# Moving the hand-over from routing to the first expert tile in a two-layer diffusion block with a 64-expert mixture

## The chip, the cores and the metric

The kernel runs on one core of one Trainium2 chip, and the metric is device time in microseconds (us). The engines named below are TensorE (PE; its weight loads are shown apart as PEld), VectorE (DVE), ScalarE (ACT) and SyncE (SP), which issues every transfer. GpSimd is hardly used.

## The reference

Two layers work on 256 latent tokens of width 1024 (layer 0 also on 256 context tokens, in its mixer alone). Layer 0 mixes tokens with a bidirectional state-space scan, layer 1 with a convolution module. After each mixer stands the same mixture of experts:

```
scores = sigmoid(h @ router_w)                      # (256, 64)
sel = scores + router_b                             # choose 4 of 8 groups, then 8 of 64 experts
gate = scores of the chosen 8, / their sum, * 2.5
routed = sum over chosen e of gate_e * ((silu(h @ w_gate[e]) * (h @ w_up[e])) @ w_down[e])
out = routed + (silu(h @ s_gate) * (h @ s_up)) @ s_down      # one shared expert
```

Experts have a hidden width of 256, and all weights are float32: 2 MB of gate and up and 1 MB of down for each expert. 64 experts are read per layer, 192 MB.

## The kernel before

**Plan.** The experts of a layer are worked in 26 tiles of 128 token slots. Tiles 0, 1 and 2 hold experts 0 to 5 ("fixed" experts, whose loads need no routing result), two to a tile. The other 58 experts are ordered on the chip by how many tokens chose them, the busiest first, and tiles 3 to 25 take two, three or four of them. Tile 3 has four (experts 6 to 9 in the order), tile 4 has two. An expert with more tokens than its slots would go to an overflow loop behind the tiles.

**Buffers and the order of loads.** Gate and up weights have six slots of 2 MB (`m.gu`), each loaded in two 1 MB halves; the down weights have eight slots of 1 MB (`m.dn`). SP runs through one hand-written order in `moe` (block `sync`): down weights of 0 to 3; when the shared expert's gate and up weights, which lie in slot 5, have been read (`sgu_ps` 1 and 2, one for each half), expert 5's halves and its down weights; then it waits for `tab_ready`, the table of expert ids in SBUF, loads expert 4's down weights (L1051; they go where the router's buffers were), reads the number of overflow pairs (`overflow_pairs`), and walks the tiles from 3 on. For each tile it reads the ids from the table with `value_load`, issues the gate and up halves (`load_gate_up_half`, L1037), each behind a wait for `gu_ps`, which PE raises twice in each tile's first product, and then the down loads (`load_down`, L1051), each behind `y_ps` of the tile that had the slot. Experts 6 and 7 take the slots of tile 0, experts 8 and 9 those of tile 1. Everything goes through one queue, so a wait holds all later loads too.

**Routing and the shared expert, as they stand before tile 0.** PE multiplies the router's logits, then turns the tokens back to rows for the gather (L1201, into `pa`), with the shared expert's gate and up products (`shared_in`, L1017, 32 matmuls for the second half of the tokens) put between to fill its waits. DVE chooses the experts (up to L1437, which raises `chosen`), PE counts with five small matmuls (L1208 to L1214, raising `cum_ps`), and DVE forms the placement matrix `sr` of tile 0 (L1095, raising `s_ready`). Then, on DVE: the product of the shared gating (L1445, behind `sgu_ps` 2 and ScalarE's Silu L1371; raises `sact_ready`), the low parts of the rows in `low_row` (L1404, 2 instructions, raise `h_lo`; the high parts are ScalarE's L1360), `sb` (L1095), the weights of the experts (L1449 to L1459), and the ranks of the experts by load: `cnt` (L1461) to the one-hot matrix `oh` (L1469) and the overflow counts up to `nbb` (L1479, which raises `parts`).

**Tile 0.** PE waits for `sact_ready` and `h_lo` and gathers the tile's tokens (`gather`, L1255, into banks 1 and 2 of `pt`), ScalarE copies them out in two halves (L1364), PE turns them (`turn`, L1263), ScalarE copies the first half of the turned block (L1368, `xt_act`) and DVE the second (`take_turned`, L1483, `xt_dve`), and PE does the tile's gate and up product (L1305, eight steps of k). Between steps k = 5 and 6 of tile 0 it turns the routing parts (`turn_parts`, L1224), ScalarE copies these (L1375), DVE forms the overflow columns (L1487 to L1495), and behind the product PE makes the tables (`tables`, L1232 to L1239), from which DVE writes the ids, `tab` (L1497, `tab_ready`). In later tiles the steps are: product, scatter (L1274), slots (L1282, L1285), gather of the next tile, turn of the activations (L1323), turn, and down product (L1338).

Of the kernel before, what the change touches and what calls it, by code (L numbers as in the profile page):

```python
# [27 lines left out]
E = 64  # L28
# [83 lines left out]
class Core:  # L112
# [11 lines left out]
    def sem(self, name):  # L124

        self.stage_sems.append(self.nc.alloc_semaphore(name=name))
        return self.stage_sems[-1]
# [981 lines left out]
def moe(nc, c, a, m, layer):  # L1109
# [9 lines left out]
        sem(n) for n in ("chosen", "cum_ps", "parts", "rtr_ps", "rtr_sb", "oh_ready", "tab_ps", "tab_ready", "wb_ready", "shared_done"))  # L1119
    r_dve, r_act = sem("r_dve"), sem("r_act")  # L1120
    s_ready, sb_ready = sem("s_ready"), sem("sb_ready")
    x_ps, x_sb, xt_ps, xt_act, xt_dve = (sem(n) for n in ("x_ps", "x_sb", "ext_ps", "ext_act", "ext_dve"))
# [24 lines left out]
    with nc.Block() as block:  # L1147
        @block.sync
        def _(sp):
            for n in range(4):  # L1150
                load_down(sp, a, m, layer, n, n, m.dn_landed[n])
            for part in range(2):
                sp.wait_ge(sgu_ps, part + 1)
                load_gate_up_half(sp, a, m, layer, 5, 5, part, m.gu_landed[5])
            load_down(sp, a, m, layer, 5, 5, m.dn_landed[5])
            sp.wait_ge(tab_ready, 1)
            load_down(sp, a, m, layer, 4, 4, m.dn_landed[4])
            pairs = overflow_pairs(sp, m)
            for g, tile in enumerate(plan):
                if g < FIXED // 2:  # L1160
                    continue
                n = tile.n
                own = range(before[g], before[g] + n)
                e = [sp.value_load(m.tab[0:1, col:col + 1], min_val=0, max_val=E - 1) for col in tile.cols]  # L1164
                for pair in range(0, n, 2):
                    for part in range(2):
                        for i in range(pair, pair + 2):
                            sp.wait_ge(gu_ps, 2 * home[own[i] - GU_SLOTS] + part + 1)
                            load_gate_up_half(sp, a, m, layer, own[i], e[i], part, m.gu_landed[own[i] % GU_SLOTS])
                if g == FIXED // 2 + 1:  # L1170
                    sp.wait_ge(shared_done, 1)
                    load_down(sp, a, m, layer, DN_SLOTS - 1, behind_shared, m.dn_landed[DN_SLOTS - 1])
                for i, at in enumerate(own):
                    if at == DN_SLOTS - 1:
                        behind_shared = e[i]
                        continue
                    if at >= DN_SLOTS:
                        sp.wait_ge(y_ps, 2 * home[at - DN_SLOTS] + 2)
                    load_down(sp, a, m, layer, at, e[i], m.dn_landed[at % DN_SLOTS])
            sp.dma_start(m.bc[:, 0, :], bc_row(a, (3, 9)[layer])).then_inc(m.bc_landed, 16)  # L1180
            spill.load(sp, pairs)
            end.move(sp)

        @block.tensor
        def _(pe):
# [13 lines left out]
            for t in range(TT):  # L1199
                for k in range(KD):  # L1200
                    mm = pe.transpose(pa[:, 2 * t + k // 4, P * (k % 4):P * (k % 4 + 1)], c.hT[:, k, P * t:P * (t + 1)], ident)  # L1201
                mm.then_inc(h_back, 1)
            shared_in(pe, c, m, 1, 4, 16).then_inc(sgu_ps, 1)
            shared_in(pe, c, m, 1, 16, 20)

# [9 lines left out]
            mm.then_inc(cum_ps, 1)  # L1215
            shared_in(pe, c, m, 1, 20, 32).then_inc(sgu_ps, 1)

# [72 lines left out]
            pe.wait_ge(h_lo, TT)  # L1290
            gather(0)
            turn(0)
            for g, tile in enumerate(plan):
# [7 lines left out]
                for k in range(KD):  # L1301
                    for at in own if k % 4 == 0 else ():
                        pe.wait_ge(m.gu_landed[at % GU_SLOTS][k // 4], 16 * (at // GU_SLOTS) + 16)
                    for i, rows in tile.pieces:
                        mm = pe.matmul(pt[rows, 0, :], XT[:, k, rows], m.gu[own[i] % GU_SLOTS][:, 512 * k:512 * (k + 1)],  # L1305
                                       start=k == 0, stop=k == KD - 1)
                    if k % 4 == 3:
                        mm.then_inc(gu_ps, 1)
                    if g == 0 and k == 5:
                        turn_parts()  # L1310
# [38 lines left out]
        def _(act):  # L1349
# [22 lines left out]
            take(0)  # L1372
            take_turned(0)
            act.wait_ge(tr_ps, 1)
            signal(act, act.copy(m.rt[0:E, 5:9, :].rearrange("p n t -> p (n t)").bitcast(BF16), pa[0:E, 1, :].bitcast(BF16)), tr_sb, 1)  # L1375
# [20 lines left out]
        def _(dve):  # L1396
# [44 lines left out]
            ch.link(dve.tensor_scalar(m.rk[:, :, 0:FIXED], m.rb[:, 1, :, 0:FIXED], 1.0, None, ALU.subtract))  # L1441
            signal(dve, tile_place(dve, ch, c, m, m.sr, plan[0]), s_ready, 1)
            dve.wait_ge(sgu_ps, 2)
            dve.wait_ge(sgu_act, 1)
            signal(dve, dve.tensor_tensor(sact, pt[:, 0:2, T:2 * T], ssg, ALU.mult), sact_ready, 1)  # L1445
            low_row(0)
            low_row(1)
            signal(dve, tile_place(dve, ch, c, m, m.sb, plan[0]), sb_ready, 1)
# [5 lines left out]
            for n in range(2):  # L1454
                ch.link(dve.tensor_copy(m.rb[:, 2 + n], per_t(w)))
                ch.link(dve.tensor_tensor(per_t(w), per_t(w), m.rb[:, 2 + n], ALU.subtract))
            ch.link(dve.tensor_copy(m.rb[:, 4], per_t(w)))
            for t in range(TT):
                ch.post(dve.tensor_copy(m.wb[:, t, :, 0:FIXED], m.rb[:, 2:5, t, 0:FIXED]))  # L1459
            cnt = pt[0:E, 3, 2 * E:2 * E + 1]  # L1460
            ch.link(dve.tensor_copy(m.col[:, 0:1], cnt))  # L1461
            key, rank, cap, over = (m.col[:, n:n + 1] for n in (6, 7, 8, 9))
            keys, ahead = m.rt[0:E, 2, 0:E], m.rt[0:E, 3, 0:E]
            ch.post(dve.tensor_tensor(keys, pt[0:E, 3, 3 * E:4 * E], c.cst[0:E, C_FRONT:C_FRONT + E], ALU.add))
            ch.link(dve.tensor_tensor(key, m.col[:, 0:1], c.cst[0:E, C_FCOL:C_FCOL + 1], ALU.add))
            ch.link(dve.scalar_tensor_tensor(out=ahead, in0=keys, scalar=key, in1=c.cst[0:E, C_LTE:C_LTE + E], op0=ALU.is_equal, op1=ALU.mult))
            ch.link(dve.scalar_tensor_tensor(out=ahead, in0=keys, scalar=key, in1=ahead, op0=ALU.is_gt, op1=ALU.add))
            ch.link(dve.tensor_reduce(rank, ahead, AX.X, ALU.add))
            ch.post(dve.tensor_scalar(m.oh[:, 0:E], c.cst[0:E, C_IE:C_IE + E], rank, None, ALU.is_equal))  # L1469
            ch.link(dve.tensor_scalar(cap, rank, TOP - 0.5, 1.0, ALU.is_lt, ALU.mult))  # L1470
# [13 lines left out]

            take_turned(0)
            dve.wait_ge(tr_ps, 1)
# [9 lines left out]
            dve.wait_ge(tab_ps, 1)  # L1496
            signal(dve, dve.tensor_copy(m.tab[:], pa[0:1, 3, 3 * NB:4 * NB + 1]), tab_ready, 1)  # L1497
            ranks = pa[:, 2, 0:TT * NB].rearrange("p (t b) -> p t b", t=TT)
# [621 lines left out]
```

## Time and profile before

| | |
|---|---|
| median of 3 runs | 1619.46 us (1618.62 to 1621.33) |
| the profiled execution's own time | 1621.32 us |
| its span in the profile | 1619.5 us |
| mean granted TensorE clock | 0.963 |
| PE, DVE, ACT busy | 1483.4, 661.7, 410.5 us (92%, 41%, 25%) |
| mixture of layer 0 | about 472 to 960 us of the span |
| mixture of layer 1 | about 1115 us to the end |
| read from memory | 526.45 MB |

Busy time of PE counts slow matmuls as well as fast ones. The granted clock is shown as a share of 2.4 GHz: 1.00 is the upper level and 0.50 the lower, 1.2 GHz. DMA share is the mean busy share of the core's 16 DMA engines.

### The profile page before, as it was taken

To read this page: it belongs to the slowest core of one execution; us is meant where nothing else is said; L and a number is where in the kernel's file an instruction comes from. 1 tells how busy PE (TensorE), PEld (TensorE's weight loads), DVE (VectorE), ACT (ScalarE), POOL (GpSimd) and SP (SyncE) were. 2 spreads that over 40 slices of the span, in tenths; PEclk is the share of its full clock that TensorE was granted. 3 is DMA by queue.
4 is the path that set the end of the run, shared out by engine and by line. 5 is a ranking of instruction groups with operands and counts; after the bars stand their busy time and mean duration, and the time that the engine had idled before them with its cause. 6 is when DMAs were issued, how large, how long until landed. Compare 5 with 4: busy or idle time off the path is not lost. (4 is left out here: it accounts for less than half of the span.)

```text
span 1619.5 us, 21305 instructions
## 1 busy us (share of the span) xinstructions
PE 1483.4 (92%) x8058; PEld 778.9 (48%) x8058; DVE 661.7 (41%) x1344; ACT 410.5 (25%) x723; POOL 3.7 (0%) x6
## 2 busy tenths in 40 slices
PE   4999999999997999999989848997899999998974
PEld 2655656566573444444434317746444444443431
DVE  2677877778344222222222216834422222222221
ACT  3333333334031121222212111033212222121211
POOL 0000000000000000000000000000000000000000
PEclk9999999999998999999999978999899999999997
DMA  9666577636645999999999966484599999999995
GB/s 378 270 271 238 214 262 273 229 126 240 232 176 205 387 423 420 422 420 421 420 420 421 420 283 288 108 325 181 215 398 421 422 420 422 421 420 421 421 421 215
DMA packets 76642, 530.01 MB, mean 327 GB/s; under 512 B 8869, under 2 KB 12389, under 8 KB 17530
## 3 DMA queue, kind: packets, MB, share of 16 engines
q1 hardware_dynamic: 76538, 528.62, 80.6%
q8 instruction: 66, 1.08, 0.3%
q14 instruction: 38, 0.31, 0.1%
HBM read 526.45 MB, written 2.14 MB: 326 GB/s over the span
## 5 line engine op out<-in xcount | busy, mean ns | idle before, releaser
L1305 PE MATMUL pt<-gu,bc 128*32 128x512 f32 (+1 forms) x1600 | 271.1, 622 | 42.5 <-DMA gu<-in_gate_up 22.0
L395 PE MATMUL pa<-hT,gu 128*128 128x512 f32 (+1 forms) x512 | 198.3, 543 | 1.9 <-ACT hT L624 1.9
L1305 PEld LDWEIGHTS pt<-gu,bc 128*32 128x32 f32 (+1 forms) x1600 | 81.9, 124 | 222.8 <-issue 222.7
L1515 DVE TENSOR_REDUCE wsl<-pt 64x1 f32<-64x3 f32 (+2 forms) x128 | 20.3, 158 | 391.6 <-PE pt L1285 389.2
L1305 PE MATMUL pt<-guy,bc 128*64 128x512 f32 (+1 forms) x384 | 148.2, 612 | 5.7 <-DMA gux<-in_gate_up 5.7
L1305 PE MATMUL pt<-gux,bc 128*64 128x512 f32 (+1 forms) x320 | 148.2, 617 | 0.0
L395 PEld LDWEIGHTS pa<-hT,gu 128*128 128x128 f32 x512 | 97.1, 191 | 91.2 <-issue 86.6
L1529 DVE TENSOR_TENSOR ys<-pt,ys 128x512 fp32r<-128x512 f32 x104 | 72.0, 692 | 160.5 <-ACT ys L1387 160.5
L1274 PE MATMUL pa<-ys,st 128*128 128x512 f32 x416 | 122.8, 418 | 5.7 <-DVE ys L1529 5.7
L1255 PE MATMUL pt<-hr,sr 128*128 128x512 f32 x416 | 111.2, 410 | 11.7 <-issue 8.3
L1378 ACT ACTIVATE sg<-pt 128x256 f32<-128x256 f32 x52 | 20.0, 385 | 387.3 <-PE pt L1305 387.3
L1338 PE MATMUL pt<-dn,actT 128*64 128x512 f32 (+1 forms) x576 | 109.4, 597 | 1.1 <-DMA dn<-in_down 1.1
L1364 ACT COPY bc<-pt 128x512 f32<-128x512 f32 x104 | 61.0, 587 | 162.4 <-PE pt L1255 162.4
L1387 ACT CAST ys<-pt 128x512 fp32r<-128x512 f32 x104 | 61.0, 586 | 159.7 <-PE pt L1338 159.7
L1338 PE MATMUL pt<-hT,actT 128*32 128x512 f32 (+1 forms) x288 | 98.6, 628 | 0.0
L1274 PEld LDWEIGHTS pa<-ys,st 128*128 128x128 f32 x416 | 70.7, 188 | 57.7 <-issue 38.8
L226 DVE SCALAR_TENSOR_TENSOR conv_out<-bc,vec,conv_out 128x512 f32<-128x512 f32 (+1 forms) x128 | 87.7, 685 | 4.5
L1255 PEld LDWEIGHTS pt<-hr,sr 128*128 128x128 f32 x416 | 75.5, 191 | 26.2 <-issue 8.6
L1305 PEld LDWEIGHTS pt<-guy,bc 128*64 128x64 f32 (+1 forms) x384 | 41.6, 128 | 80.8 <-issue 80.8
L1483 DVE COPY bc<-pt 128x512 f32<-128x512 f32 x52 | 36.0, 692 | 93.2 <-PE pt L1263 93.1
L1338 PE MATMUL pt<-dnz,actT 128*32 128x512 f32 (+1 forms) x160 | 62.2, 624 | 8.6 <-DMA dny<-in_down 8.6
L1338 PE MATMUL pt<-dny,actT 128*32 128x512 f32 (+1 forms) x128 | 62.1, 631 | 0.0
(346 smaller groups left out, 1778.1 us busy)
## 6 DMA issues: line engine op xcount, KB each, us to landing
gu<-in_gate_up SPq DMA_DIRECT2D x176, 1024.0 KB, 25.9
dn<-in_down SPq DMA_DIRECT2D x64, 1024.0 KB, 26.9
guy<-in_gate_up SPq DMA_DIRECT2D x40, 1024.0 KB, 26.2
gux<-in_gate_up SPq DMA_DIRECT2D x40, 1024.0 KB, 26.7
hT<-in_down SPq DMA_DIRECT2D x32, 1024.0 KB, 26.6
dn<-in_ada_rest SPq DMA_DIRECT2D x28, 1024.0 KB, 16.6
gu<-in_w_in SPq DMA_DIRECT2D x7, 3072.0 KB, 11.1
dnz<-in_down SPq DMA_DIRECT2D x16, 1024.0 KB, 26.1
```

The source lines that it names most:

```text
L226: ins = dve.scalar_tensor_tensor(out=out, in0=at(tap), scalar=w(tap), in1=out, op0=ALU.mult, op1=ALU.add)
L395: mm = pe.matmul(out[:, 0:2 * T - t0], w[:, k, :], c.hT[:, k, t0:2 * T], start=k == 0, stop=k == KD - 1)
L1255: mm = pe.matmul(pt[:, 1 + h, :], m.sr[:, t, :], m.hr[:, part, t, 512 * h:512 * (h + 1)], start=part + t == 0, stop=part + t == 2)
L1274: mm = pe.matmul(pa[:, 2 * t + h, :], m.st[:, g % 2, P * t:P * (t + 1)], m.ys[:, part, 512 * h:512 * (h + 1)], start=g + part == 0, stop=F ...
L1305: mm = pe.matmul(pt[rows, 0, :], XT[:, k, rows], m.gu[own[i] % GU_SLOTS][:, 512 * k:512 * (k + 1)], start=k == 0, stop=k == KD - 1)
L1338: mm = pe.matmul(pt[rows, 3 - h, :], scaled[:, j, rows], m.dn[own[i] % DN_SLOTS][:, cols], start=j == 0, stop=j == 1)
L1364: signal(act, act.copy(X[:, 512 * h:512 * (h + 1)], pt[:, 1 + h, :]), x_sb, 2 * g + h + 1)
L1378: signal(act, act.activation(m.sg[:, 0:F], pt[:, 0, 0:F], ACT.Silu), silu_done, g + 1)
L1387: act.copy(m.ys[:, 0, 512 * h:512 * (h + 1)], pt[:, 3 - h, :]).then_inc(y_hi, 1)
L1483: signal(dve, dve.tensor_copy(XT[:, 4:8, :].rearrange("p k s -> p (k s)"), pt[:, 2, :]), xt_dve, g + 1)
L1515: dve.tensor_reduce(m.wsl[rows, :], pieces[rows, i, :], AX.X, ALU.add).then_inc(wsl_ready, 1)
L1529: dve.tensor_tensor(m.ys[:, 1, cols], pt[:, 3 - h, :], m.ys[:, 0, cols].bitcast(F32), ALU.subtract).then_inc(y_lo, 1)
```

## The change

Six edits, all in the function `moe`, so each takes effect once in either layer.

1. **Expert ids on their own.** DVE's chain from `cnt` to `oh` (seven instructions) moves ahead of `sb` and of the expert weights. Behind the gather of tile 0, PE multiplies the 64 ids alone (`ids_ps`), and DVE copies them to the table ahead of `wb` (`ids_ready`). Later only the overflow part of the table is copied at `tab_ready`.
2. **SP** waits for `ids_ready` in place of `tab_ready`. Expert 4's down load moves behind the gate and up loads of tile 3, with the wait for `tab_ready`. The read of the overflow count moves behind all loads of the tiles.
3. **Shared gating on PE.** Of the 32 matmuls, 10 rather than 16 stand between the turned rows and the wait for `chosen`, and 18 rather than 12 behind the counting matmuls. `sgu_ps` 1 is therefore raised behind the counting.
4. **Low parts** of the rows come ahead of DVE's wait for the shared gating.
5. **The turn of the routing parts** comes a step of k earlier in tile 0's product.
6. **ScalarE copies both halves** of the turned block of tile 0; DVE's copy is gone.

```diff
@@ sync
             load_down(sp, a, m, layer, 5, 5, m.dn_landed[5])
-            sp.wait_ge(tab_ready, 1)
-            load_down(sp, a, m, layer, 4, 4, m.dn_landed[4])
-            pairs = overflow_pairs(sp, m)
+            sp.wait_ge(ids_ready, 1)
...
                             load_gate_up_half(sp, a, m, layer, own[i], e[i], part, m.gu_landed[own[i] % GU_SLOTS])
+                if g == FIXED // 2:
+                    sp.wait_ge(tab_ready, 1)
+                    load_down(sp, a, m, layer, 4, 4, m.dn_landed[4])
...
             sp.dma_start(m.bc[:, 0, :], bc_row(a, (3, 9)[layer])).then_inc(m.bc_landed, 16)
+            pairs = overflow_pairs(sp, m)
@@ tensor
-            shared_in(pe, c, m, 1, 4, 16).then_inc(sgu_ps, 1)
-            shared_in(pe, c, m, 1, 16, 20)
+            shared_in(pe, c, m, 1, 4, 14)
...
-            shared_in(pe, c, m, 1, 20, 32).then_inc(sgu_ps, 1)
+            shared_in(pe, c, m, 1, 14, 16).then_inc(sgu_ps, 1)
+            shared_in(pe, c, m, 1, 16, 32).then_inc(sgu_ps, 1)
...
             gather(0)
+            pe.wait_ge(ids_oh, 1)
+            pe.matmul(pa[0:1, 3, 3 * NB:3 * NB + E], m.pixb[0:E, :], m.oh[:, 0:E], start=True, stop=True).then_inc(ids_ps, 1)
             turn(0)
...
-                    if g == 0 and k == 5:
+                    if g == 0 and k == 4:
                         turn_parts()
@@ scalar
             take_turned(0)
+            act.wait_ge(xt_ps, 2)
+            signal(act, act.copy(XT[:, 4:8, :].rearrange("p k s -> p (k s)"), pt[:, 2, :]), xt_dve, 1)
@@ vector
             signal(dve, tile_place(dve, ch, c, m, m.sr, plan[0]), s_ready, 1)
+            low_row(0)
+            low_row(1)
             dve.wait_ge(sgu_ps, 2)
             dve.wait_ge(sgu_act, 1)
             signal(dve, dve.tensor_tensor(sact, pt[:, 0:2, T:2 * T], ssg, ALU.mult), sact_ready, 1)
-            low_row(0)
-            low_row(1)
+            cnt = pt[0:E, 3, 2 * E:2 * E + 1]
+            ch.link(dve.tensor_copy(m.col[:, 0:1], cnt))
...
+            ch.link(dve.tensor_reduce(rank, ahead, AX.X, ALU.add))
+            signal(dve, dve.tensor_scalar(m.oh[:, 0:E], c.cst[0:E, C_IE:C_IE + E], rank, None, ALU.is_equal), ids_oh, 1)
             signal(dve, tile_place(dve, ch, c, m, m.sb, plan[0]), sb_ready, 1)
...
             ch.link(dve.tensor_copy(m.rb[:, 4], per_t(w)))
+            dve.wait_ge(ids_ps, 1)
+            signal(dve, dve.tensor_copy(m.tab[:, 0:E], pa[0:1, 3, 3 * NB:3 * NB + E]), ids_ready, 1)
...
-            take_turned(0)
             dve.wait_ge(tr_ps, 1)
...
-            signal(dve, dve.tensor_copy(m.tab[:], pa[0:1, 3, 3 * NB:4 * NB + 1]), tab_ready, 1)
+            signal(dve, dve.tensor_copy(m.tab[:, E:NB + 1], pa[0:1, 3, 3 * NB + E:4 * NB + 1]), tab_ready, 1)
```

## Rows read from the trace of the kernel before

**Rows 1.** The page's forty slices of the span: DMA share, in tenths.

```profile
DMA  9666577636645999999999966484599999999995
```

**Rows 2.** Windows: stretch, its us, busy time of PE, PEld, DVE, ACT, POOL, clock, DMA share, GB/s.

```profile
560.60:563.10 2.50, 2.50 (x28) 0.77 (x24) 0.00 (x0) 0.00 (x0) 0.00 (x0) 1.00 0.15 56
564.00:940.00 376.00, 351.80 (x2112) 159.80 (x2104) 94.12 (x220) 81.17 (x154) 0.00 (x0) 0.99 1.01 420
1137.20:1152.90 15.70, 12.52 (x65) 5.71 (x65) 5.96 (x33) 2.54 (x4) 0.00 (x0) 0.73 0.00 0
1203.60:1205.50 1.90, 1.90 (x24) 0.60 (x20) 0.00 (x0) 0.00 (x0) 0.00 (x0) 1.00 0.29 121
1360.00:1597.00 237.00, 208.81 (x1354) 91.54 (x1350) 54.08 (x130) 45.61 (x87) 0.00 (x0) 0.96 1.01 420
```

**Rows 3.** Timeline of SP's queue in layer 1: start, us, line, transfer, count.

```profile
1152.89 0.33 SPq L1051 DMA_DIRECT2D dnz<-in_down  x1
1156.39 13.67 SPq L1037 DMA_DIRECT2D gu<-in_gate_up  x8
...
1204.54 6.40 SPq L1037 DMA_DIRECT2D gu<-in_gate_up  x8
```

**Rows 4.** Timeline of layer 0, around the choice and tile 0's product.

```profile
480.45 3.74 PE L1017 MATMUL pt<-hT,gux 128*128 128x128 f32 x32
482.80 0.23 DVE L1437 CAST dnz<-dnz 128x128 bf16<-128x128 f32 x1
484.02 0.19 PE L1208 MATMUL pt<-dnz,tub 128*128 128x64 bf16 x1
487.48 0.60 ACT L1371 ACTIVATE bc<-pt 128x512 f32<-128x512 f32 x1 [5.77 <-PE pt L1017]
491.52 3.75 PE L1255 MATMUL pt<-hr,sr 128*128 128x512 f32 x8 [4.13 <-issue]
499.27 7.73 PE L1305 MATMUL pt<-gu,bc 128*64 128x512 f32 x24 [1.30 <-issue]
```

**Rows 5.** Timeline of layer 1, from the choice to tile 0's product.

```profile
1126.56 0.23 DVE L1437 CAST dnz<-dnz 128x128 bf16<-128x128 f32 x1
...
1127.28 2.94 PE L1017 MATMUL pt<-hT,gux 128*128 128x128 f32 x24
...
1131.05 0.69 DVE L1445 TENSOR_TENSOR bc<-pt,bc 128x512 f32<-128x512 f32 x1 [2.62 <-ACT bc L1371]
1131.77 2.48 DVE L1404 TENSOR_TENSOR hr<-pa,hr 128x1024 fp32r<-128x1024 f32 x2
...
1137.77 0.14 DVE L1461 COPY mcol<-pt 64x1 f32<-64x1 f32 x1
1137.82 1.97 PE L1263 MATMUL pt<-cst,bc 128*128 128x128 f32 x8 [0.73 <-ACT bc L1364]
...
1139.03 0.59 ACT L1368 COPY bc<-pt 128x512 f32<-128x512 f32 x1 [1.26 <-PE pt L1263]
1139.13 0.25 DVE L1469 TENSOR_SCALAR oh<-cst,mcol 64x64 bf16<-64x64 f32 x1
...
1141.31 0.69 DVE L1483 COPY bc<-pt 128x512 f32<-128x512 f32 x1
...
1142.10 7.17 PE L1305 MATMUL pt<-gu,bc 128*64 128x512 f32 x24 [2.31 <-issue]
```

**Rows 6.** Timeline of PE: the gather and turn of tile 1, layer 1.

```profile
1154.48 2.12 PE L1255 MATMUL pt<-hr,sr 128*128 128x512 f32 x8 [1.71 <-DVE sr L1095]
...
1157.33 1.09 PE L1263 MATMUL pt<-cst,bc 128*128 128x128 f32 x8 [0.51 <-ACT bc L1364]
```

**Rows 7.** The chain that ended last: tile 1's product at the upper clock.

```profile
1162.00 6.87 PE pt L1305 x32
```

**Rows 8.** Windows again, for the granted clock.

```profile
1152.70:1157.30 4.60, 2.40 (x12) 1.70 (x10) 3.31 (x10) 1.17 (x2) 0.00 (x0) 1.00 0.63 228
1463.30:1466.50 3.20, 2.87 (x16) 0.90 (x20) 0.00 (x0) 0.00 (x0) 0.00 (x0) 0.50 1.01 422
```

More of the change, by code:

```diff
@@ L1120, in moe @@
     r_dve, r_act = sem("r_dve"), sem("r_act")
+    ids_oh, ids_ps, ids_ready = sem("ids_oh"), sem("ids_ps"), sem("ids_ready")
     s_ready, sb_ready = sem("s_ready"), sem("sb_ready")
@@ L1445, in _ @@
             signal(dve, dve.tensor_tensor(sact, pt[:, 0:2, T:2 * T], ssg, ALU.mult), sact_ready, 1)
-            low_row(0)
-            low_row(1)
+            cnt = pt[0:E, 3, 2 * E:2 * E + 1]
+            ch.link(dve.tensor_copy(m.col[:, 0:1], cnt))
+            key, rank, cap, over = (m.col[:, n:n + 1] for n in (6, 7, 8, 9))
+            keys, ahead = m.rt[0:E, 2, 0:E], m.rt[0:E, 3, 0:E]
+            ch.post(dve.tensor_tensor(keys, pt[0:E, 3, 3 * E:4 * E], c.cst[0:E, C_FRONT:C_FRONT + E], ALU.add))
+            ch.link(dve.tensor_tensor(key, m.col[:, 0:1], c.cst[0:E, C_FCOL:C_FCOL + 1], ALU.add))
+            ch.link(dve.scalar_tensor_tensor(out=ahead, in0=keys, scalar=key, in1=c.cst[0:E, C_LTE:C_LTE + E], op0=ALU.is_equal, op1=ALU.mult))
+            ch.link(dve.scalar_tensor_tensor(out=ahead, in0=keys, scalar=key, in1=ahead, op0=ALU.is_gt, op1=ALU.add))
+            ch.link(dve.tensor_reduce(rank, ahead, AX.X, ALU.add))
+            signal(dve, dve.tensor_scalar(m.oh[:, 0:E], c.cst[0:E, C_IE:C_IE + E], rank, None, ALU.is_equal), ids_oh, 1)
             signal(dve, tile_place(dve, ch, c, m, m.sb, plan[0]), sb_ready, 1)
@@ L1457, in _ @@
             ch.link(dve.tensor_copy(m.rb[:, 4], per_t(w)))
+            dve.wait_ge(ids_ps, 1)
+            signal(dve, dve.tensor_copy(m.tab[:, 0:E], pa[0:1, 3, 3 * NB:3 * NB + E]), ids_ready, 1)
             for t in range(TT):
                 ch.post(dve.tensor_copy(m.wb[:, t, :, 0:FIXED], m.rb[:, 2:5, t, 0:FIXED]))
[L1460 to L1469, printed above, removed]
             ch.link(dve.tensor_scalar(cap, rank, TOP - 0.5, 1.0, ALU.is_lt, ALU.mult))
```

## The prediction

> **What bounds the kernel now.** I read the page's slices first, then windows over each mixture, then SP's queue, and last the timelines between the choice of the experts and tile 0. In the slices the reader is to see two long runs of full DMA, each behind a hollow [rows 1]. The windows put numbers on it. From 564 to 940 us and from 1360 to 1597 us the DMA engines are busy all the time at 420 GB/s [rows 2]; 1 MB takes 2.5 us at that rate. So the end of each mixture is the time at which the full stream began, plus bytes, and TensorE only waits in its last third (208.8 us busy of 237) [rows 2].
>
> What sets the start of that stream? There are two candidates. One is the hollow at the hand-over, where for 15.7 us nothing is moved [rows 2]. Expert 4's load goes out at 1152.89, right behind the table, and the first load with a routed id at 1156.39 [rows 3]. The other is a second, short hole, which decides: near 561 us and near 1204 us the DMA engines have run dry again (busy 0.15 over 2.5 us, 0.29 over 1.9 us) while TensorE is busy without a gap [rows 2], and the queue goes on at 1204.54, with loads that wait for tile 3's product [rows 3]. At that place the stream has caught up with TensorE. From there on it never pauses. The end therefore hangs on when TensorE reaches tile 3, thus on the chain ahead of tile 0, and not on the hollow itself as long as the short hole still exists. I looked at that chain from S, the end of the shared gating on TensorE.
>
> **Chain from S before.** Layer 0: S is 487.4; the gather starts at 491.52 and the product at 499.27 [rows 4]. Layer 1: S is 1127.28 + 2.94 = 1130.2 and the product starts at 1142.10 [rows 5]. Both take 11.9 us. It is made of Silu 0.60, VectorE's product 0.69, two low parts 2.48, gather, copy, turn, copy, and between them some 0.1 us for each hand-over [rows 4, 5]. TensorE idles 4.13 us ahead of the gather [rows 4]; its clock falls, and the next work runs at half rate: the gather took 3.75 us in layer 0 [rows 4] against 2.12 for tile 1, and the turn 1.97 [rows 5] against 1.09 [rows 6]. The first six steps of k took 7.73 and 7.17 us [rows 4, 5], where at the upper clock eight take 6.87, so six take 5.15 [rows 7]: 2.6 and 2.0 us lost.
>
> **The change, part by part.**
>
> Shared gating, 10 + 18 matmuls. A matmul takes 0.234 us (32 instructions, two for each, in 3.74) [rows 4]. Layer 0: the counting waited for TensorE, 484.02 with the choice ready at 483.03 [rows 4]; now it can start 0.9 earlier, then six more matmuls stand behind it, +1.3 (18 take 4.2 and not 2.94). S is 0.4 later. Layer 1: TensorE came to the choice when it was ready (1126.79) [rows 5], and now waits 1.4 there, so nothing is gained and S is 1.3 later. The first half of expert 5's load, let go by `sgu_ps` 1, comes one or two us later; SP waits there with the second half and expert 5's down load behind it, and the hollow hides it.
>
> Low parts ahead of the gating. They run while TensorE does the 18 matmuls: VectorE starts them behind `s_ready`, some 1.2 us into these, and needs 2.48 [rows 5], so they end about half a us ahead of S. The gather starts at S + 0.1 + 0.60 + 0.1 + 0.69 + 0.1 = S + 1.6 and not S + 4.1: -2.5 in each layer. Without that cover the gain would be nothing.
>
> ScalarE copies both halves. VectorE's copy began at 1141.31, behind its ranks and overflow counts, while the turn had ended at 1139.8 [rows 5]. ScalarE takes the second half at once, 0.59 us. At the lower clock that is -1.5 in layer 1. In layer 0 the turn ends at 491.52 + 3.75 + 0.7 + 1.97 = 498.0, the product could start at 498.8 and did at 499.27: -0.5.
>
> Those three give, with the clock as before, 0.4 - 2.5 - 0.5 = -2.6 in layer 0 and 1.3 - 2.5 - 1.5 = -2.7 in layer 1, together -5.3 us.
>
 Then the product starts at S + 1.6 + 2.85 (gather start to turn, 1154.48 to 1157.33) + 1.1 (turn) + 0.9 (copy of the second half and two hand-overs) = S + 6.5, which is 5.4 less than 11.9. Layer 0: 0.4 - 5.4 - 2.6 = -7.6. Layer 1: 1.3 - 5.4 - 2.0 = -6.1. Together -13.7. Between the end of the gather and the product stand 2.8 us with only the 1.1 us turn in them, a thinner stretch than any that I found at the upper level. I expect the clock to fall there in one layer of the two, at 2 to 2.6 us for the slow steps: -13.7 + 2.0 = -11.7.
>
> Ids on their own. On TensorE it is one matmul in the wait for the copied rows (0.7 us, hidden; uncovered 0.2). TensorE waits there for `ids_oh`, with the turn and the product behind it. VectorE ends the shared gating at S + 1.5 and then needs 1.6 (1137.77 to 1139.38) [rows 5], so S + 3.1, ahead of the gather's end at S + 3.7. VectorE's own wait for `ids_ps` comes some 3 us later and finds it done; the ids are in the table near S + 6.8. SP needs 3.2 us for one count and four ids [rows 3], so 0.64 each, and is ready at S + 9.4. It then waits for the first half of the product, S + 9.9. The hollow shrinks from 15.7 to some 8 us in layer 1, but only experts 6 and 7 can be loaded then (4 halves, 10 us). The next loads, 8 and 9, wait for tile 1's product as before, at 1162.0 + 3.4 = 1165.4 less the gain D [rows 7], with expert 4's load behind them.
>
> Does the stream keep up? It starts about 1.2 us behind an issue (issued at 1204.54, full again near 1205.7) [rows 2, 3]. Before, the load of experts 8 and 9 began when the four halves issued from 1156.39 were through, 1156.4 + 1.2 + 10 = 1167.6. Now it begins at 1165.4 + 1.2 - D, with 2.5 for expert 4's load behind it: 1169.1 - D. The stream is D - 1.5 earlier, and the short hole has 1.4 to 1.7 us free (1.9 x 0.71, more with its edges) [rows 2]; layer 0's has 2.1 (2.5 x 0.85). So the short hole closes almost, and TensorE still sets the start: all of D arrives at the end. The early ids themselves add nothing. Bounds: from 0 to 2.5 us lost in each layer, if the hole is not really free time. I take 0. The Trainium skill, "DMA: Bandwidth & Descriptors", section "Anatomy of one DMA", fits about 2.0 us of fixed cost to each transfer (from another issuing engine). By an estimate from that page the stream would be another 0.8 us late, and layer 1 would lose up to that; the short hole speaks for 1.2.
>
> The turn of the parts a step earlier needs `parts`, S + 9.1 by VectorE's chain, before S + 10.8: no wait. The tables come right behind the product, as before: 0. The overflow count read at the end costs SP under 1 us while it waits for the tiles: 0. The later `tab_ready` is some 14 us ahead of its use.
>
> **Rivals.** (a) The clock falls after the gather in both layers. Speaking for it: the thin stretch of 2.8 us. It costs 2.0 in each: -9.7, 1611.6. The Trainium skill, "TensorE: Matmul & The Clock Gate", section "Part 4: PE-mode transpose", says that a transpose does not count as busy time as a product does. By that rule this rival is the forecast; the trace has no such stretch without a product beside it.
> (b) The clock falls ahead of the gather as it did before: -5.3, 1616.0. Against it: the gap of 1.71 us [rows 6].
> (c) The stream is the limit: expert 4's load and the second start cost 2.5 in each layer beyond the forecast: -11.7 + 5 = -6.7, 1614.6. It decides if the short hole is under 1.5 us.
> (d) Slower. The new wait for the choice lowers the clock, and the 18 matmuls behind it take 8.4 and not 4.2 us: +4.2 in each layer on top of -2.7, so +3.0 in all, 1624.3. It decides once that costs over 2.7 a layer. Against it: the new idleness is only 1.4 and 0.2 us; for it: layer 0's clock had just come back.
> (e) The change doesn't reach the end, since the stream's start hangs on something I have not seen: 1621. Against it: the dry DMA under a busy TensorE in both layers.
> (f) All at the upper clock: -13.7, 1607.6.
>
> **How the numbers follow.** The sums are made against the profiled execution's 1621.3 us, which is 1.9 above the median of the three runs. The forecast is 1609.6 by the profile and 1607.8 by the median; I give 1609.0. Chances: forecast 0.41, (f) 0.13, (a) 0.14, (b) 0.11, (c) 0.07, (d) 0.06, (e) 0.08. The range 1605.0 to 1616.0 holds the first five, 0.86, less their tails. A measurement of this kernel can tell 0.2% (3.2 us) from no change. Faster by more: 0.86; within it: 0.08 (e); slower: 0.06 (d).
>
> **What the profile would show.** Right: gather of tile 0 1.6 us behind S, 2.1 us long, product 6.5 behind S; clock at 1.00 from the choice to the gather; first routed load near S + 10; DMA empty again until tile 1's product, and almost no dry spot at tile 3. Wrong: a clock of 0.50 in the 18 matmuls or in the gather; TensorE waiting for `ids_oh`; a stream that starts at tile 1 and whose end is not D earlier.

## The result, and the profile after

The changed kernel takes 1611.32 us (median of 5 runs, 1608.33 to 1613.02) against 1619.46 (5 runs, 1618.62 to 1623.37). The ratio is 0.9941, with a 95% interval of 0.9924 to 0.9957: 8 us by the medians, 7 to 12 by the interval. Measured again later, with its own runs of the kernel before, it took 1611.11 against 1620.25, ratio 0.9936 (0.9923 to 0.9950). The forecast was 1609.0, in a range of 1605 to 1616.

The profiled execution took 1608.33 us, its span is 1606.5, and it is the fastest of the five; it stands 13.0 us below the profile of before, and 1.5 us of that were there before the first edit acts (the four down loads of layer 0 went out at 470.39 and not 471.93). So stages are compared below from that point of each layer.

SP's queue before, the down loads of the fixed experts and the load that tile 3's product lets go (layer 0), then the down loads of layer 1 (start, us, line, transfer, count):

```profile
471.93 1.95 SPq L1051 DMA_DIRECT2D dn<-in_down  x4
...
562.26 6.33 SPq L1037 DMA_DIRECT2D gu<-in_gate_up  x8
...
1115.66 1.93 SPq L1051 DMA_DIRECT2D dn<-in_down  x4
```

The same queue in the profile after, layer 0 and then layer 1 (`dnz` is expert 4's down load):

```profile
470.39 1.97 SPq L1051 DMA_DIRECT2D dn<-in_down  x4
...
496.59 21.91 SPq L1037 DMA_DIRECT2D gu<-in_gate_up  x8
518.54 0.43 SPq L1051 DMA_DIRECT2D dnz<-in_down  x1
...
553.12 6.35 SPq L1037 DMA_DIRECT2D gu<-in_gate_up  x8
...
1106.94 1.95 SPq L1051 DMA_DIRECT2D dn<-in_down  x4
...
1132.99 23.10 SPq L1037 DMA_DIRECT2D gu<-in_gate_up  x8
...
1190.69 6.45 SPq L1037 DMA_DIRECT2D gu<-in_gate_up  x8
```

The first routed load of layer 1 goes out at 1132.99, 26.0 us behind the down loads (1106.94); before it was 40.7 (1156.39 less 1115.66) [rows 3]. But the run of eight now lasts 23 us and not 13.7: its second half stands in the wait for tile 1. What counts is the load that tile 3's product lets go. It came 88.9 us behind the down loads before [rows 3], now 83.8: 5.1 us. In layer 0 it came 90.3 us behind them and now 82.7: 7.6. The moment at which that load goes out is called tile 3's release below, and is given in us behind the layer's down loads.

TensorE's chain in layer 1, profile after (timeline; idle time and its releaser in brackets):

```profile
1117.97 0.20 PE L1210 MATMUL pt<-dnz,tub 128*128 128x64 bf16 x1 [1.09 <-DVE dnz L1444]
...
1118.41 4.29 PE L1017 MATMUL pt<-hT,gux 128*128 128x128 f32 x36
...
1119.59 2.48 DVE L1411 TENSOR_TENSOR hr<-pa,hr 128x1024 fp32r<-128x1024 f32 x2
...
1124.26 2.10 PE L1258 MATMUL pt<-hr,sr 128*128 128x512 f32 x8 [1.57 <-DVE bc L1454]
...
1127.10 1.09 PE L1266 MATMUL pt<-cst,bc 128*128 128x128 f32 x8 [0.61 <-ACT bc L1369]
...
1128.46 0.58 ACT L1380 COPY bc<-pt 128x512 f32<-128x512 f32 x1
...
1129.15 4.51 PE L1310 MATMUL pt<-gu,bc 128*64 128x512 f32 x20 [0.96 <-ACT bc L1373]
...
1139.47 2.83 PE L1258 MATMUL pt<-hr,sr 128*128 128x512 f32 x8 [1.65 <-DVE sr L1095]
```

The shared gating ends at 1122.70. The gather follows 1.56 us later and takes 2.10, the turn 1.09, and the product starts 6.45 us behind the gating; before it was 11.9 [rows 5]. Layer 0 has 6.48. The low parts (L1411) lie under the 18 matmuls and end 0.6 us ahead of them. ScalarE's second copy (L1380) follows its first at once.

Windows of the profile after (us, busy time of PE, PEld, DVE, ACT, POOL, granted clock, DMA share, GB/s):

```profile
1117.90:1139.40 21.50, 16.71 (x117) 10.50 (x117) 13.63 (x52) 4.33 (x7) 0.00 (x0) 1.00 0.69 253
1140.70:1144.00 3.30, 3.00 (x11) 2.10 (x11) 0.50 (x2) 1.54 (x3) 0.00 (x0) 0.50 1.00 415
1145.20:1152.20 7.00, 7.00 (x34) 2.30 (x32) 2.00 (x4) 1.17 (x2) 0.00 (x0) 1.00 0.02 7
1189.69:1190.69 1.00, 1.00 (x12) 0.26 (x8) 0.00 (x0) 0.00 (x0) 0.00 (x0) 1.00 0.91 377
1190.69:1191.69 1.00, 1.00 (x16) 0.37 (x12) 0.00 (x0) 0.00 (x0) 0.00 (x0) 1.00 0.34 107
```

From the counting to tile 1's gather the clock stays at 1.00, where before it was at 0.50 for 10 to 14 us. Then, in layer 1, it falls for 3.4 us in tile 1's gather (second row), which took 2.83 us and not 2.12 [rows 6]; in layer 0 of this profile it did not fall there (2.13 us). In the third row the DMA engines are empty for 7 us: experts 6 and 7 have been loaded, and 8 and 9 wait for tile 1. The last two rows are the short hole at tile 3, in the microsecond ahead of the issue at 1190.69 and the one behind it. Summed over its surroundings it is 0.95 us of dry DMA now, against 1.7 before. What is left lies behind the issue: the earlier loads are all but through when the new ones go out, and these need about 1 us to start. TensorE still sets the start, with less than 1 us to spare.

### The profile page after: what moved, and what is told of

It reads as the page before. It is cut to its first block and busy times, and to the rows that moved or that the text cites. A ratio compares the mean times of both kernels' runs of the same rounds, so it can differ in the third digit from the quotient of the medians.

```text
span 1606.5 us, 21313 instructions
## 1 busy us (share of the span) xinstructions
PE 1475.3 (92%) x8060; PEld 776.6 (48%) x8060; DVE 660.7 (41%) x1344; ACT 411.3 (26%) x725; POOL 3.7 (0%) x6
## 5 line engine op out<-in xcount | busy, mean ns | idle before, releaser
L1310 PE MATMUL pt<-gu,bc 128*32 128x512 f32 (+1 forms) x1600 | 263.2, 609 | 41.6 <-DMA gu<-in_gate_up 21.2
## 6 DMA issues: line engine op xcount, KB each, us to landing
gu<-in_gate_up SPq DMA_DIRECT2D x176, 1024.0 KB, 25.9
guy<-in_gate_up SPq DMA_DIRECT2D x40, 1024.0 KB, 26.1
```

## The experiments

All were timed in five rounds against the kernel before, which took 1619.7, 1620.3 and 1621.1 us in the three groups of runs. "The changed kernel" is 1611.3 and 1611.1.

**Low parts back behind the gating.**

```diff
-            low_row(0)
-            low_row(1)
             dve.wait_ge(sgu_ps, 2)
...
             signal(dve, dve.tensor_tensor(sact, pt[:, 0:2, T:2 * T], ssg, ALU.mult), sact_ready, 1)
+            low_row(0)
+            low_row(1)
```

> The changed kernel with the low parts of the rows back behind the shared gating. Theory (the clock is the larger part of the gain): the gap ahead of the gather is 4.1 us again, the clock falls in it, the gather takes 2.7 to 3.8 us and not 2.1, the turn 2.0 and not 1.1, and the first steps of the product run at half rate: 2.5 + 2.4 + 2.0 to 2.6 us more in each layer, some 14 us in all at most, so 1619 to 1625. Rival (only the wait counts, the clock is a side matter): 2.5 us in each layer, 1616.3.

1620.4 us (11 runs), ratio 0.9999 (0.9990 to 1.0008): without this edit, nothing is left of the gain. Layer 0 of its profile, timeline and one window:

```profile
491.32 3.75 PE L1258 MATMUL pt<-hr,sr 128*128 128x512 f32 x8 [4.13 <-issue]
...
495.80 1.97 PE L1266 MATMUL pt<-cst,bc 128*128 128x128 f32 x8 [0.59 <-ACT bc L1369]
498.55 5.97 PE L1310 MATMUL pt<-gu,bc 128*64 128x512 f32 x16 [0.78 <-issue]
```

```profile
489.70:503.20 13.50, 10.51 (x29) 5.80 (x31) 7.87 (x34) 2.34 (x4) 0.00 (x0) 0.50 0.31 130
```

The same 4.13 us gap as before, and 13.5 us at the lower level behind it. In layer 1 the gap is the same, but the lower level lasts for 3.4 us only, through the gather (3.66 us), and the product starts 10.6 us behind the gating and not 11.4 as in layer 0. Two low parts cost 2.5 us a layer; by the medians this costs 4.5. The rival (only the wait, 1616.3) falls.

**The same gap, filled.** Four products of constants stand in it, and the gather overwrites their bank.

```diff
+            for _ in range(4):
+                pe.matmul(pt[:, 2, :], ident, c.cst[:, 0:512], start=True, stop=True)
             pe.wait_ge(sact_ready, 1)
             pe.wait_ge(h_lo, TT)
```

> As the run with the low parts undone, but with four products of 128x512 (0.85 us each, 3.4 us together) on TensorE in the 4.1 us gap; the gather overwrites what they write. They are extra work, and the output is the same. Theory: the clock stays at 2.4 GHz through gather, turn and product, and only the wait is left, 2.5 us in each layer more than the changed kernel: 1616.3. Rival (the clock doesn't matter, or the extra work costs): no better than the run without them.

1614.3 us (0.9960, 0.9948 to 0.9973), 6 us less than without the filling, though 7.2 us of extra products were added (3.60 us in each of two layers). The gather starts no earlier. Its rows in layer 0, timeline and window:

```profile
485.67 3.60 PE L1293 MATMUL pt<-cst 128*128 128x512 f32 x8
489.97 2.09 PE L1258 MATMUL pt<-hr,sr 128*128 128x512 f32 x8 [0.70 <-issue]
...
492.80 1.09 PE L1266 MATMUL pt<-cst,bc 128*128 128x128 f32 x8 [0.61 <-ACT bc L1371]
```

```profile
485.90:505.30 19.40, 15.48 (x83) 7.34 (x82) 12.89 (x49) 4.33 (x7) 0.00 (x0) 1.00 0.62 228
```

Same wait, clock at 1.00, gather 2.09 and turn 1.09, and the product starts 9.0 us behind the gating in both layers: 2.5 more than in the changed kernel, as expected. This is the clock's share by itself. The time is 2 us better than expected; why is not shown. Its layer 1 shows another effect, the one that I had given a chance of 0.06:

```profile
1122.03 0.20 PE L1210 MATMUL pt<-dnz,tub 128*128 128x64 bf16 x1 [1.57 <-DVE dnz L1446]
...
1122.46 5.91 PE L1017 MATMUL pt<-hT,gux 128*128 128x128 f32 x36
```

```profile
1123.30:1126.50 3.20, 3.20 (x17) 3.20 (x17) 0.31 (x1) 0.00 (x0) 0.00 (x0) 0.50 0.69 212
```

TensorE waited 1.57 us for the choice, and the 18 matmuls behind the wait took 5.91 and not 4.29 us. This order of the matmuls is the changed kernel's, but in the two profiles of the changed kernel itself the 18 matmuls took 4.29 us in all four layers, behind waits of 0.33 to 1.32 us.

**Early ids undone** (edits 1 and 2; SP waits for the whole table again, and VectorE's chain to the ids goes back behind the weights).

```diff
-            sp.wait_ge(ids_ready, 1)
+            sp.wait_ge(tab_ready, 1)
+            load_down(sp, a, m, layer, 4, 4, m.dn_landed[4])
+            pairs = overflow_pairs(sp, m)
...
-            pe.wait_ge(ids_oh, 1)
-            pe.matmul(pa[0:1, 3, 3 * NB:3 * NB + E], m.pixb[0:E, :], m.oh[:, 0:E], start=True, stop=True).then_inc(ids_ps, 1)
```

> The changed kernel with edits 1 and 2 undone: no separate copy of the ids, SP waits for the whole table, expert 4's down load and the count first. The other edits stay. Theory (the hollow at the hand-over doesn't set the end, TensorE's chain does): same time as the changed kernel or up to 1.2 us less, since expert 4's load is back in the hollow: 1610 to 1611.5. The first routed load goes out some 8 us later and the end doesn't move. Rival (the early ids bring the gain): 7 to 13 us slower, near the kernel before.

1608.6 us (0.9926, 0.9913 to 0.9939), 1.4 us below what was expected. SP's queue in layer 0:

```profile
472.62 2.04 SPq L1051 DMA_DIRECT2D dn<-in_down  x4
...
507.05 14.61 SPq L1037 DMA_DIRECT2D gu<-in_gate_up  x8
...
556.29 6.34 SPq L1037 DMA_DIRECT2D gu<-in_gate_up  x8
```

The first routed load went out 34.4 us behind the down loads and not 26, tile 3's release came at 83.7, the short hole was dry for 3 us and not 0.95, and the kernel is not slower. By the medians it is 2.6 us faster than the changed kernel; the intervals of the two ratios overlap.

**Expert 4's down load between the pairs.**

```diff
-                if g == FIXED // 2:
-                    sp.wait_ge(tab_ready, 1)
-                    load_down(sp, a, m, layer, 4, 4, m.dn_landed[4])
...
                 for pair in range(0, n, 2):
+                    if g == FIXED // 2 and pair == 2:
+                        sp.wait_ge(tab_ready, 1)
+                        load_down(sp, a, m, layer, 4, 4, m.dn_landed[4])
```

> The changed kernel with one thing moved: expert 4's down load goes out between the two pairs of tile 3's gate and up loads, where the DMA engines lie idle for 6 us, and not behind them. Theory: the stream gains 2.5 us, the short hole at tile 3 opens again, and what the end lost against TensorE (0.4 us in layer 0, 0.8 in layer 1 by the profile) comes back: 1.2 us less, 1610.1. Rival: the hole is no free time, the stream is the limit throughout, and the end moves by 2.5 us in each layer, 1606.3; or nothing moves.

1609.8 us (0.9927, 0.9914 to 0.9940), as expected by the median, though its profile shows no stage that became shorter: tile 3 lets its load go 83.6 and 83.8 us behind the down loads, as in the changed kernel. The interval, 1605.8 to 1610.0 us, does not shut out the rival's 1606.3 by itself; the unmoved release does. The window over the short hole of layer 1, in the changed kernel and here:

```profile
1189.70:1193.70 4.00, 4.00 (x40) 1.04 (x32) 0.00 (x0) 0.00 (x0) 0.00 (x0) 1.00 0.77 264
```

```profile
1191.40:1195.40 4.00, 4.00 (x44) 1.28 (x40) 0.95 (x2) 0.00 (x0) 0.00 (x0) 1.00 0.24 78
```

The hole opens by 2.4 us, which is the moved megabyte, and TensorE is busy through it in both. The hole is free time. That the expected 1.2 us came back is not shown: the 1.4 us between the medians are within the spread.

**The changed kernel once more**, with no edit.

> The changed kernel as it is, once more, for a second profile and more runs beside the versions of it. Theory: 1611 again, within 1 us; the product of tile 0 starts 6.5 us behind the end of the shared gating, and the clock stays at 2.4 GHz up to there, but falls for 3.4 us at tile 1's gather in one layer or both (1.2 us each). Rival: the first profile's clock was luck and falls ahead of tile 0 here.

1611.1 us. The product starts 6.46 us behind the gating in both layers, and in both the clock falls for 3.4 us at tile 1's gather (18.84 and 18.87 us from product to product, where layer 0 of the first profile has 17.70). From the down loads to tile 3's release it gains 6.7 and 5.1 us. Its span, 1609.8, is 9.7 below that of before.

**VectorE copies the second half again.**

```diff
-            act.wait_ge(xt_ps, 2)
-            signal(act, act.copy(XT[:, 4:8, :].rearrange("p k s -> p (k s)"), pt[:, 2, :]), xt_dve, 1)
...
+            take_turned(0)
             dve.wait_ge(tr_ps, 1)
```

> The changed kernel with VectorE copying the second half of tile 0's turned block again. Theory: VectorE reaches that copy only behind its counts, 8.9 us after the end of the shared gating, so the product starts at 9.7 and not 6.5: 3.2 us in each layer, 1617.7, and up to 2 us more in each where the clock falls in the longer gap (1622). Rival (a copy is a copy): ScalarE's second copy stands behind its first, which costs as much as VectorE's wait; no change, 1611.

1617.8 us (0.9987, 0.9978 to 0.9996), 6.6 more than the changed kernel. Its layer 1:

```profile
1137.34 0.69 DVE L1490 COPY bc<-pt 128x512 f32<-128x512 f32 x1
1138.13 3.68 PE L1310 MATMUL pt<-gu,bc 128*64 128x512 f32 x8 [4.23 <-issue]
```

The product starts 9.7 us behind the gating in both layers, as expected. In that gap of 4.2 us the clock falls, and from tile 0's product to tile 1's it takes 20.0 and 20.2 us, against 17.7 to 18.9 in the changed kernel, which has a slow spell of its own at tile 1.

**The old split of the shared gating** (edit 3 undone).

```diff
-            shared_in(pe, c, m, 1, 4, 14)
+            shared_in(pe, c, m, 1, 4, 16).then_inc(sgu_ps, 1)
+            shared_in(pe, c, m, 1, 16, 20)
...
-            shared_in(pe, c, m, 1, 14, 16).then_inc(sgu_ps, 1)
-            shared_in(pe, c, m, 1, 16, 32).then_inc(sgu_ps, 1)
+            shared_in(pe, c, m, 1, 20, 32).then_inc(sgu_ps, 1)
```

> The changed kernel with edit 3 undone: 16 shared matmuls ahead of the wait for the choice and 12 behind. Theory: the shared gating ends 0.4 us earlier in layer 0 and 1.3 in layer 1, and the low parts still fit ahead of it: 1.7 us less in all, 1609.6. Rival: the counting comes later, so placement and low parts do too, and the gather waits for these; no gain, or 1 us slower.

1606.6 us (0.9918, 0.9904 to 0.9931): 4.5 us faster than the changed kernel, where 1.7 were expected. There is no wait for the choice in its timeline. The gating ends 15.2 and 14.5 us behind the down loads (15.6 to 15.9 in the changed kernel), which is the 1.7 us that were expected; and tile 1's gather ran at the upper level in both layers:

```profile
1138.82 2.12 PE L1258 MATMUL pt<-hr,sr 128*128 128x512 f32 x8 [1.65 <-DVE sr L1095]
```

**Low parts alone**, in the kernel before.

```diff
             signal(dve, tile_place(dve, ch, c, m, m.sr, plan[0]), s_ready, 1)
+            low_row(0)
+            low_row(1)
...
-            low_row(0)
-            low_row(1)
             signal(dve, tile_place(dve, ch, c, m, m.sb, plan[0]), sb_ready, 1)
```

> The kernel before with one edit: the low parts of the rows ahead of the shared gating. Theory: the gap ahead of the gather is 1.6 us and the clock stays up, so gather and turn run at 2.4 GHz, but VectorE reaches the second half of the turned block only behind its weights, ranks and counts, some 7.0 us behind the low parts' old end, less the 2.5 us that are gone; the product starts 9.4 us behind the shared gating and not 11.9, and its first steps may run slow: 2.5 us in each layer, 1614.5, and up to 2.5 less in each where the clock holds (1610). Rival (each edit works only with the others): no change, 1619.5.

1615.6 us (0.9965, 0.9952 to 0.9979). The product starts 9.4 us behind the gating, as worked out, and the clock falls in the gap of 3.9 us ahead of it, in both layers: -5.5 us against the kernel before, near the slow end of what was expected.

**A faster version: tile 1's rows placed early.** VectorE places them ahead of the table (they need only the fixed experts' ranks); edit 3 is undone, and expert 4's load stands between the pairs.

```diff
+            dve.wait_ge(x_ps, 2)
+            signal(dve, tile_place(dve, ch, c, m, m.sr, plan[1]), s_ready, 2)
             dve.wait_ge(tab_ps, 1)
...
-                if g < last:
+                if 0 < g < last:
                     dve.wait_ge(x_ps, 2 * g + 2)
```

> The changed kernel with edit 3 undone, expert 4's down load between the pairs, and VectorE placing tile 1's rows (it needs only the fixed experts' ranks) ahead of the table instead of behind it. Theory: the 1.65 us wait ahead of tile 1's gather goes in each layer, the clock no longer falls there (1.2 us each), and edit 3 undone gives 1.7: 7.4 us less than the changed kernel, 1603.9. Rival: the stream of loads is now the limit, and only 1 to 3 us arrive at the end, 1608 to 1610.

1602.1 us (0.9887, 0.9872 to 0.9902): 18 us under the kernel before, and 9 under the changed one. Tile 1's gather follows without a gap, and the clock holds:

```profile
1135.77 0.27 PE L1288 MATMUL pt<-idb,sb 128*128 128x128 bf16 x2
1135.85 2.09 PE L1258 MATMUL pt<-hr,sr 128*128 128x512 f32 x8
```

**Three runs for the early ids.** The first has neither early ids nor the new split (low parts, ScalarE's copies and the earlier turn of the parts are left); the other two are the faster version with expert 4's load put back behind tile 3's, and without early ids.

> The changed kernel with edits 1, 2 and 3 undone: of the change only the low parts, ScalarE's two copies and the earlier turn of the parts are left. Theory (the end hangs on TensorE's chain alone): as the changed kernel with edit 3 undone, 1606.6, within 1 us. Rival A (the early ids cost time, as the run with them undone hinted): 2 us less, 1604.5. Rival B (the early ids are needed once TensorE is earlier): 2 us more.

> As the fastest version so far (edit 3 undone, tile 1's rows placed early, expert 4's down load between the pairs), but with expert 4's down load behind tile 3's gate and up loads as in the changed kernel. Theory: the short hole is closed to 0.9 us and no less, so TensorE still sets the start: 1602, within 1 us. Rival (the stream is the limit in this order): up to 2.5 us in each layer more, 1604 to 1607.

> As the fastest version so far, but without the early ids: SP waits for the whole table and loads expert 4's down weights first. Theory: tile 1 begins 2.9 us earlier against the table now, so the 10 us of loads of experts 6 and 7, which go out behind the table, are not through when those of 8 and 9 are let go; the stream becomes the limit where its dry time (3 us) is less than what TensorE gained: between 0 and 3 us in each layer more, 1602 to 1608. Here alone the early ids could pay. Rival (they never pay): 1602 or less.

1606.0 us (0.9909, 0.9894 to 0.9924) against 1606.6 with the ids; 1603.4 (0.9888, 0.9873 to 0.9903) with expert 4's load late; 1602.4 (0.9885, 0.9870 to 0.9900) without the ids, against 1602.1 with them. All three differences are within the spread (the last group's kernel before took 0.8 us more than the one of the runs beside it). The second came out 0.4 us outside the 1 us that was expected. SP's queue of the last one, layer 1, shows the stream just keeping up:

```profile
1134.67 0.33 SPq L1051 DMA_DIRECT2D dnz<-in_down  x1
1138.17 11.85 SPq L1037 DMA_DIRECT2D gu<-in_gate_up  x8
...
1184.67 6.37 SPq L1037 DMA_DIRECT2D gu<-in_gate_up  x8
```

The first routed load goes out at 1138.17, 33.0 us behind the down loads, where the changed kernel has 26.0, and tile 3's release still comes at 79.5 us, as in the version with the ids (79.7). The dry time at tile 3 is down to 0.9 us.

## Why the prediction was right or wrong

**What bounds the kernel: shown.** The end follows TensorE's arrival at tile 3, not the hollow at the hand-over. In three pairs of kernels the first routed load went out 7.5 to 8.8 us earlier in the one than in the other, and the end came no earlier for it. Layer 0 and layer 1, in us, the first two behind the down loads:

| kernel | first routed load | tile 3's release | behind it, both layers |
|---|---|---|---|
| changed, second profile | 25.9, 26.1 | 83.6, 83.8 | 970.4 |
| without early ids | 34.4, 34.1 | 83.7, 83.5 | 967.8 |
| edit 3 undone | 25.6, 24.8 | 82.1, 81.4 | 970.1 |
| the same, without early ids | 33.1, 33.0 | 81.2, 81.2 | 968.2 |
| faster version, expert 4's load late | 24.6, 25.1 | 79.4, 79.9 | 968.8 |
| faster version, without early ids | 33.4, 33.0 | 79.8, 79.5 | 967.2 |

The last column is the time from layer 0's release to layer 1's down loads plus that from layer 1's release to the end. The release itself moved by 11 us over the 14 profiles (79.4 to 90.3), while the last expert weights of a layer landed 394.1 to 395.6 us behind it in all 28 layers. So what TensorE gains ahead of tile 3 reaches the end of the stream. The dry hole at tile 3 was opened from 0.95 to over 3 us at no cost. Rivals (c), the stream as the limit, and (e), no effect on the end, fall with these.

**Low parts and ScalarE's copies: right in their place and size.** 6.45 to 6.50 us from the gating to the product, against a forecast of 6.5, in each of the 18 layers in which both edits stand. Undone one by one they cost 9 and 6.6 us. They don't add up as terms: with either undone a gap of over 4 us is left (4.1 ahead of the gather, 4.2 ahead of the product) in which the clock falls. In the kernel before, the low parts alone gave 5.5 us and left a gap of 3.9; the change without the low parts gave nothing. The forecast's "without that cover the gain would be nothing" was meant for 5 us; without the low parts the whole gain was gone.

**The clock: right in kind, wrong in place.** It stays at 2.4 GHz through gather, turn and the start of the product in all 18 layers, so the 2.0 us that the forecast took for a fall between gather and product did not come. Rival (a) falls too, though its 1611.6 us is the figure nearest to the measured time, and with it what the Trainium skill says in "TensorE: Matmul & The Clock Gate", section "Part 4: PE-mode transpose", as I had applied it: a stretch of 2.8 us with the 1.1 us turn in it, and besides that at most the 0.2 us product of the ids, did not lower the clock here. (Six of the 18 layers have no product of the ids.) Rival (b) is what the low parts' undoing shows, so the row of 1.71 us had been the right one to weigh. The slow spell came where I had costed nothing: at tile 1's gather, behind the 1.65 us wait for `sr`, in five of the six layers that have the change or all of it but expert 4's place, and in both layers without early ids, where the wait is 1.7 us. It costs 1.2 us (18.85 against 17.70 from product to product).

**Edit 3: its own term was right, a side effect had none.** I had it as +1.7 us in all; undone, it gives 4.5. In the profiles the gating ends 0.4 to 0.6 and 1.3 us earlier with the old split, which is the forecast's 1.7. Of the rest some 2.3 us are the slow spells at tile 1 in both layers, which do not appear with the old split beside the other edits: in none of four layers, against seven of eight with the new one. Over all profiles that have the wait of 1.65 to 1.72 us at tile 1 it is one of eight layers with the old split (layer 1 of the low parts alone) and nine of fourteen with the new. That the split causes the spell is not shown by itself; no run moved that wait alone. The other side that the forecast gave, a fall of the clock in the new wait (rival d, 0.06), is seen in single layers: behind waits of 1.57 and, in the kernel with VectorE's copy, 1.91 us, the 18 matmuls took 5.9 and 5.7 us; in the other twelve layers with the new split, behind 0.29 to 1.32 us, they took 4.29. It does not decide the sign, as the rival had it.

**The sum.** By the second profile of the changed kernel, tile 3 is let go 6.7 and 5.1 us earlier, 11.8 together, where -11.7 was the forecast; that these agree is partly chance, since two slow spells of 1.2 us at tile 1 stand in the place of one of 2.0 ahead of tile 0. From there to the end of the span 2.1 us are lost again: 554.1 against 553.4 us from the release to layer 1's down loads, and 416.3 against 415.0 from layer 1's release to the end. So 9.7 us arrive, and the step "all of D arrives at the end" held for 9.7 of 11.8; this is why 1611 was measured and not 1609. What these 2.1 us are stays open. The stream's lateness at tile 3 is not the cause, since the kernel with the wide hole has them as well (554.2, 415.7). The table points at the early ids: in each of the three pairs the stretch behind the release is 1.6 to 2.6 us shorter without them. Over all 14 profiles it is 967.2 to 968.9 us without them and 968.5 to 970.4 with them. These are single profiles, and which step would cost this is not shown.

**Early ids: no gain, as forecast.** "The early ids themselves add nothing" holds, also in the faster version, where I had expected their lack to cost 0 to 3 us a layer. They may even cost something: in each of the three pairs of the table the kernel without them has the lower median, by 2.6, 0.6 and 1.0 us, each within the spread. The forecast of the hole had its slack too small: it left 0 to 0.2 us of it in layer 1, and 0.95 stayed. The hollow was mis-sized too: nothing moved for 3.1 us in layer 1, where "some 8" was forecast and the forecast's own first load, at S + 10, gives 4 or less. Neither changes the time.

## What to carry to other kernels

Find the last place where the loads run dry while the compute engine is busy. Here only what came ahead of it on the compute engine moved the end, and 8 us off a larger idle stretch of the DMA engines were worth nothing. Cost a gap on TensorE twice, as time and as the clock behind it: here 2.5 us of waiting were worth 4.5, and a gap that was left elsewhere took back what another edit had won. A filler that is split to let an urgent result through should leave no new wait ahead of that result: here undoing the new split gave 4.5 us.

## What the runs showed of the hardware

Waits of TensorE of 1.57 to 1.91 us sometimes lowered the clock for 3.4 us and sometimes didn't, in the same kernel and the same place (1.65 us ahead of tile 1's gather: held in layer 0 and fell in layer 1 of one execution). The wait of 1.57 us ahead of tile 0's gather never did, in 22 layers. A gap of 4.1 to 4.2 us was followed by 0.50 in all six layers that have one unfilled, and one of 3.9 us in both of its layers. Such spells may account for part of the spread of single runs: in both groups of the changed kernel (1608.3 to 1613.0 and 1607.2 to 1611.6 us) the fastest run has the highest mean clock, 0.973 and 0.975, against 0.967 to 0.971 for the others.

At tile 3's release, with the queue empty or nearly so, the DMA engines were back at over half their share 1.0 to 1.2 us behind the issue, in all 28 layers.
